# Forgetting attention on VectorE: the row maximum of a unit issued ahead of the normalisation of the unit before

**Profile.** One profiled execution on the slowest core, in us unless ns is written; L12 is line 12 of the kernel. 1 busy time (PEld: TensorE's weight loads), 2 busy tenths in 40 slices (PEclk: granted clock), 3 DMA queues, 4 the chain that ended last, 5 costly groups with the idle time before them and its releaser, 6 DMA issues.

```text
span 1736.4 us, 24406 instructions
## 1 busy us (share of the span) xinstructions
PE 1610.5 (93%) x9375; PEld 1500.9 (86%) x9375; DVE 984.7 (57%) x1846; ACT 434.2 (25%) x914; POOL 579.3 (33%) x312
## 2 busy tenths in 40 slices
PE   5979999999889799967899999999999999999996
PEld 5879999988789798856787998998999989989995
DVE  6756767687432574748554564545445445454456
ACT  4133534345211263622322210100101101001013
POOL 6322213122123313117232343443443434434443
PEclk9989999999989899988999999999999999999998
DMA  6432212221334211025532011111111111112115
GB/s 184 76 86 62 74 50 76 61 66 46 98 130 148 67 46 53 31 78 166 184 105 88 28 49 49 49 39 34 60 48 36 48 48 49 39 33 60 48 36 101
DMA packets 129614, 122.88 MB, mean 71 GB/s; under 512 B 7453, under 2 KB 116377, under 8 KB 129537
## 3 DMA queue, kind: packets, MB, share of 16 engines
q1 hardware_dynamic: 93513, 66.38, 13.2%
q10 hardware_dynamic: 34824, 51.13, 9.5%
q0 software_dynamic: 1200, 4.33, 1.4%
HBM read 94.00 MB, written 27.92 MB: 70 GB/s over the span
## 4 chain that ended last, share of the span: by engine, by line
PE 82%; DVE 12%; DMA 2%; issue 2%; ACT 1%; POOL 0%; SPq 0%; ACTq 0%; POOLq 0%; DVEq 0%
PE bank L682 17%; PE bank L683 17%; PE bank L684 17%; PE bank L688 6%; PE bank L690 6%; PE bank L689 6%; PE bank L714 4%; PE bank L835 2%; DVE m L1972 1%; PE bank L806 1%; DVE m_l L1956 1%; PE bank L805 1%; DVE ssb L1720 1%; DMA gm<-d_mfox 1%; DVE pt_l L1524 1%
## 5 line engine op out<-in xcount | busy, mean ns | idle before, releaser
L575 POOL TENSOR_TENSOR ring_h<-raw,att 128x1024 fp32r<-128x1024 f32 x108 | 209.6, 1940 | 999.0 <-PE bank L684 822.7
L682 PE MATMUL bank<-m_h,ring_h 128*128 128x352 f32 x1056 | 340.7, 323 | 0.7 <-DVE m_l L1524 0.7
L683 PE MATMUL bank<-m_l,ring_h 128*128 128x352 f32 x1056 | 338.6, 321 | 0.0
L684 PE MATMUL bank<-m_h,ring_l 128*128 128x352 f32 x1056 | 338.4, 320 | 0.0
L576 POOL TENSOR_TENSOR ring_l<-raw,ring_h 128x1024 fp32r<-128x1024 f32 x108 | 290.0, 2685 | 8.5
L682 PE MATMUL bank<-ht_h,ring_h 128*128 128x352 f32 x840 | 279.8, 333 | 0.2 <-DVE vqn L1535 0.2
L684 PE MATMUL bank<-ht_h,ring_l 128*128 128x352 f32 x840 | 273.5, 326 | 0.0
L683 PE MATMUL bank<-ht_l,ring_h 128*128 128x352 f32 x840 | 273.3, 325 | 0.0
L682 PEld LDWEIGHTS bank<-m_h,ring_h 128*128 128x128 f32 x1056 | 198.1, 188 | 1.2 <-DVE m_l L1524 0.8
L683 PEld LDWEIGHTS bank<-m_l,ring_h 128*128 128x128 f32 x1056 | 198.4, 188 | 0.3
L684 PEld LDWEIGHTS bank<-m_h,ring_l 128*128 128x128 f32 x1056 | 198.0, 188 | 0.0
(11 more groups left out here) (280 smaller groups left out, 2665.3 us busy)
## 6 DMA issues: line engine op xcount, KB each, us to landing
raw<-in_w_up SPq DMA_DIRECT2D x44, 512.0 KB, 3.9
raw<-in_w_in SPq DMA_DIRECT2D x35, 512.0 KB, 3.9
raw<-in_w_down SPq DMA_DIRECT2D x22, 512.0 KB, 3.6
d_gate<-gst ACTq DMA_DIRECT2D x48, 176.0 KB, 1.9
gm<-d_gate ACTq DMA_DIRECT2D x8, 528.0 KB, 4.4
d_mfox<-mst ACTq DMA_DIRECT2D x8, 528.0 KB, 2.9
gm<-d_gate ACTq DMA_DIRECT2D x24, 176.0 KB, 2.4
gm<-d_mfox ACTq DMA_DIRECT2D x24, 176.0 KB, 3.0
```

The costliest lines, as they stand in the source:

```text
L575: order.link(nc.gpsimd.tensor_tensor(high, src, zero.to_broadcast(list(src.shape)), ALU.add))
L682: nc.tensor.matmul(out, wh, xh, start=start, stop=False)
L683: nc.tensor.matmul(out, wh, xl, start=False, stop=False)
L684: return nc.tensor.matmul(out, wl, xh, start=False, stop=stop)
```

**Starting point.**

- median of 3 runs: 1737.76 us
- the profiled execution, time / span: 1738.49 us / 1736.4 us
- TensorE (PE) busy: 1610.5 us, 93%
- VectorE (DVE) busy: 984.7 us, 57%
- ScalarE (ACT) busy: 434.2 us, 25%
- 180 to 270 us (a middle pair): PE / DVE busy: 86.59 / 63.22 us
- 270 to 360 us (a middle pair): PE / DVE busy: 87.23 / 62.62 us
- 360 to 400 us (into the last pair): PE / DVE busy: 37.31 / 31.56 us
- 400 to 440 us (the last pair): PE / DVE busy: 35.77 / 31.59 us

**Reference program.**

```python
def fox_prompt(q, k, v, logf):
    b, s, h, d = q.shape                       # 1, 1024, 8, 64
    nb = s // Q_BLOCK                          # Q_BLOCK = 128
    cum = jnp.cumsum(logf, axis=1).transpose(0, 2, 1)
    ...
    def block(args):
        i, qi, ci = args
        sc = jnp.einsum('bqhd,bkhd->bhqk', qi, k, preferred_element_type=jnp.float32) * SCALE
        sc = sc + ci[..., :, None] - cum[:, :, None, :]
        qpos = i * Q_BLOCK + jnp.arange(Q_BLOCK)
        sc = jnp.where(kpos[None, :] <= qpos[:, None], sc, -jnp.inf)
        p = jax.nn.softmax(sc, axis=-1)
        return jnp.einsum('bhqk,bkhd->bqhd', p.astype(v.dtype), v)
```

**Modification.** In each step of VectorE's loop over the units, the reciprocal and the multiplication of unit g-1 are moved behind the row maximum of unit g. What they compute is the same, and the other engines' programs are the same.

```diff
             for p in range(PAIRS):
                 for s in range(NU + 4 if p == LAST else NU):
                     g = NU * p + s
-                    if g >= 1 and s <= NU:
-                        u = g - 1
-                        w = width(*UNITS[u % NU][1:])
-                        dve.wait_ge(exp_done, u + 1)
-
-                        wait(dve, p_ready, u)
-                        link(V.reciprocal(att[:, 6:7], att[:, 4 + u % 2:5 + u % 2]))
-                        V.tensor_scalar(ssb[:, u % 2, 0:w], ssb[:, u % 2, 0:w], att[:, 6:7], None, ALU.mult
-                                        ).then_inc(p_ready, 1)
                     if p and s < NU and s % HEAD_U == 0:
                         dve.wait_ge(negc_in, 32 * p + 16 * (s // HEAD_U + 1))
                     if s < NU:
...
                         V.tensor_scalar(att[:, 2 + s % 2:3 + s % 2], att[:, 0:1], -1.0, None, ALU.mult
                                         ).then_inc(mx_ready, 1)
+                    if g >= 1 and s <= NU:
+                        u = g - 1
+                        w = width(*UNITS[u % NU][1:])
+                        dve.wait_ge(exp_done, u + 1)
+
+                        wait(dve, p_ready, u)
+                        link(V.reciprocal(att[:, 6:7], att[:, 4 + u % 2:5 + u % 2]))
+                        V.tensor_scalar(ssb[:, u % 2, 0:w], ssb[:, u % 2, 0:w], att[:, 6:7], None, ALU.mult
+                                        ).then_inc(p_ready, 1)
```

**Forecast.** TensorE was taken to set the pace from 95 to 445 us. Losses of 2.8 us (step 3) and 3.2 us (last pair) less 1.5 us gave +4.5 us, a little absorbed: 1741.8 us, range 1735.5 to 1747.5 us.

**Effect.** New time over old: 1.0065, so slower.

The kernel with the change takes 1748.97 us, the median of 6 runs (1746.29 to 1751.83), against 1737.9 us beside it. The ratio is 1.0065 (95% interval 1.0053 to 1.0079), so the change costs about 11 us: slower, as forecast, but more than twice the forecast 4 us and outside the range. The profiled execution after took 1747.95 us.

The account below looks back on a forecast made before the run.

Parts of the forecast that it names:

- TensorE sets the pace and VectorE waits for the scores: From 95 to 445 us: VectorE mostly arrives early, 40 of 64 row maxima preceded by a wait, 67.3 us in all.
- Step 3, no filler behind the scores, 0.7 us four times: In each pair, transposes without filler cover wait for maximum and normalisation; some 0.7 us lost four times, 2.8 us.
- Where a whole filler chunk stands between, nothing is lost: Between scores and transposes, about 3.9 us of TensorE work covers the moved 0.5 to 0.9 us, so no loss.
- Step 0 of the last pair: Half a chunk gives only about 1.9 us of cover; moved 0.8 us lost, one of four steps totalling 3.2 us.
- Steps 6 and 8 of that pair: Last pair, half a chunk of cover: moved 0.8 us lost at each, part of 3.2 us for steps 0, 6, 8, 14.
- steps 4 and 5, step 13: Last pair, among the other steps: VectorE is late already or waits for ScalarE, so the moved work fits without loss.
- Steps 14 and 15: Last pair: step 14 counted among four steps losing the moved 0.8 us; step 15 among those where it fits.
- Earlier exponentials give back 1.5 us: Where VectorE is late, earlier maximum and exponential give back 1.5 us of the 3.1 us normalisations waited for exponentials.
- The stated way to the faster side: If VectorE's lateness in steps 4-7 and 12-15 sets the pace, stalls of about 1.8 us go: near 1733 us; faster 0.13.
- a lower clock as a danger: If longer stalls lower TensorE's granted clock, 0.96 in the last pair, the kernel gets slower still; no size given.

**Why the prediction was right in its direction and wrong in its size.**

The main cause of the 11 us: VectorE's normalisation was moved out of idle time ahead of the scores into the stretch between the scores and the transposes that TensorE does next, and in about a dozen of the 64 steps the TensorE work there does not cover it. By the starts of the same matmuls in the two traces TensorE falls 8.4 us behind during the attention stage, nearly all of it in these steps. With the new order in the first three pairs of heads alone the kernel lost 3.6 us; with steps 3 and 7 of these pairs left in the old order it lost nothing that can be measured (ratio 1.000, 0.999 to 1.001), though 41 normalisations were still moved. In its trace TensorE still fell 1.7 us behind in these pairs, against 3.6 us with the change, and 1.3 us of that came back with the clock; so these two steps hold most of that loss and not all of it.

**TensorE sets the pace and VectorE waits for the scores: right.** VectorE's waits for scores grew from 67.3 us to 91.6 us and its busy time did not grow. Idle time of VectorE was worth something here, since work that others wait for was being done in it.

**Step 3, no filler behind the scores, 0.7 us four times: right mechanism, size too high.** In the second and third pair the transposes start 1.8 us later relative to the scores, but the value products behind them had waited before, so 0.55 us is left. In the first and last pair it is 0.1 to 0.3 us; in the first the transposes had waited 2.79 us before, too. Together about 1.5 us instead of 2.8 us.

**"Where a whole filler chunk stands between, nothing is lost": this step failed.** In step 7 of the first three pairs a chunk (24 matmuls) of about 3.9 us stands there, and 0.8 us is lost each time, 2.4 us in all. The prediction set the whole chunk against the moved 0.5 to 0.9 us. It left out what VectorE does in the same time already, and its collision with GpSimd, which splits streamed weights into a high and a low part: a TENSOR_TENSOR of 128x1, 0.16 us elsewhere, took 1.92 us in the third pair, in the trace of before as well, and ended where GpSimd's instruction (2.39 us) did. With that the slack in this step was already gone. No run took the collision out of this step, so that its share is read from the traces.

**Step 0 of the last pair, forecast at 0.8 us: under-sized.** The moved normalisation of 128x1024 took 1.91 us instead of 0.75 us, beside GpSimd's split, and TensorE's wait there grew from 1.41 to 3.44 us; two steps later it was 2.5 us further behind, about 0.5 us of it with 3.4 us at the lower clock that followed the wait. This normalisation moved alone cost 1.7 us (0.5 to 3.8 us). Steps 6 and 8 of that pair, counted at 0.8 us each, lost 0.75 and 0.5 us at their transposes, of which 0.2 and 0.3 us came back one step later; steps 4 and 5, counted at nothing, lost 0.4 us. At step 13, where VectorE is late already and nothing was forecast, the transposes began 2.3 us later, but before they had waited 1.87 us for their second bank, so about 0.5 us was lost. Steps 14 and 15 cost about 1.5 us where 0.8 us was counted.

The Trainium skill, "SBUF — State Buffer", section "SBUF: two separate sides", says that VectorE and GpSimd share one pair of ports under an exclusive lock, which a VectorE instruction needs in a two-port mode or, against a GpSimd operation that reads SBUF, with two SBUF inputs, and that the loser waits for the whole instruction. This case's traces agree: beside the split the SBUF to SBUF TENSOR_SCALAR of 128x1024 took 1.91 us instead of 0.75 us and the 128x1 TENSOR_TENSOR 1.92 us, while the RECIPROCAL (0.17 us) took no longer than elsewhere.

**Earlier exponentials give back 1.5 us: this step failed, nothing came back.** Where VectorE was late the maximum did move ahead, by some 1.1 us relative to TensorE's matmuls in step 4 of the third pair (0.77 us behind the old start, with TensorE 1.87 us behind), but no later matmul gained from it. The 3.1 us that normalisations had waited for exponentials did go. The kernel with the new order in the first three pairs but for steps 3 and 7, whose moved normalisations are nearly all covered, was no faster (1738.58 against 1738.1 us). The stated way to the faster side, near 1733 us, had the same root.

**Nothing was forecast behind the stage; 3.2 us of the profiled difference lies there.** Part goes with TensorE's clock, which is granted at two levels, 2.4 and 1.2 GHz. The record of the clock has 107.1 us at the lower one before and 117.9 us after. From 450 to 520 us it is 20.5 us before and where only the first three pairs changed, and 23.9 us with the change, with step 0 of the last pair alone and with the last pair without step 0; the last two each lost 1.8 us between 459 and 494 us. The prediction named a lower clock as a danger and put no number on it. It isn't regular, though: with the low parts issued ahead of the normalisation the two low stretches there, 22 us later, again made 20.5 us. Most of the rest, 6.8 us more of low clock with the change between 520 and 900 us, cost nearly nothing: TensorE was 8.6 us behind at 494 us and 8.7 us at 870 us. Another 1.9 us of the profiled execution is lost between 870 and 1060 us, with one wait of 1.6 us in the FFN; in none of the six other kernels did TensorE fall back there, and what set it off stays open.

**What else could have been the cause.** Not the later release of the transpose banks by itself. The low parts, which release them, do come last in several waits (in step 7 and at step 0 of the last pair), since VectorE does them behind the moved normalisation. But with the low parts issued ahead of the normalisation, which frees the banks earlier, the kernel took 1761.67 us, 23.6 us more than before: 13.5 us of it from step 3 to step 7 of the two middle pairs, where the normalisation now met GpSimd, and in step 7 of the first and third pair TensorE waited 0.97 us for the normalisation instead of 0.76 us for the low part. Not an even cost of every moved instruction: three quarters of them, in the first three pairs, cost a third of the whole, and 41 of them cost nothing measurable. Not the clock alone, since the first three pairs lost 3.6 us with 103.5 us of low clock, less than before. The new order in the first three pairs, at step 0 of the last pair, and in the rest of the last pair cost 3.6, 1.7 and 4.0 us alone, 9.3 us of 11 us; the rest lies within the intervals. Whether the two parts of the last pair cost more together (7.8 to 9.6 us, interval 4.9 to 10.6 us) stays open.

**What to carry to other kernels.**

Idle time of an engine that waits for an input is a good place for work that others need soon; before such work is moved behind the wait, find for each step what its consumer has to do meanwhile, and take the smallest such cover, not the usual one. The cover is to be read from VectorE's real times in that step: look for small instructions with odd durations (here 1.9 us for one column), since here they mark where VectorE waits for GpSimd and the slack is gone. Issue a VectorE instruction that such a collision can hit ahead of GpSimd's and not behind it: started 0.09 us behind it, the normalisation took 2 us longer.

**What the runs showed of the hardware.**

- VectorE operations of 128x1 with two inputs (TENSOR_TENSOR) that started while a GpSimd instruction of the split ran ended 0.01 to 0.02 us behind it, all eight of them in the attention stage of the kernel before (1.00 to 2.27 us); the other 24 took 0.16 us. RECIPROCAL and TENSOR_SCALAR of 128x1 took 0.14 to 0.17 us there as elsewhere.
- A normalisation of 128x384 took 0.42 us when it started 0.22 us ahead of GpSimd's second split instruction and 2.47 us when it started 0.09 us behind it; the GpSimd instruction took 2.34 to 2.43 us either way.
- Five waits of TensorE of 3.3 to 4.0 us at the higher level of the clock (over four traces) went with a stretch at the lower level that began between 0.6 us before and 0.8 us behind the wait's end: 0.51 of full speed from 210 to 217 us in the kernel with the low parts first. So a wait of 4.0 us at step 3 had become a loss of 5.7 us by step 7.
- A stall in the attention stage could cost as much again some 20 to 90 us later, in code that was unchanged: 1.8 us between 459 and 494 us in two profiled executions, each with 3.4 us more at the lower clock there. It is not in every run: the fastest run of one of the two took 1737.92 us, no more than the kernel before.
